# Local-attention scores from two full-height products per head, with the band mask as chunk rows in their free half

### What is the reference?

```python
def rmsnorm(x, g):
    r = lax.rsqrt(jnp.mean(x * x, axis=-1, keepdims=True) + EPS)
    return (x * r) * g

def swa_sink_attention(q, k, v, sinks):          # 8 query heads, 2 key heads of 64, after rotary
    # queries in blocks of 128; kb, vb: the block before and the block itself, 256 keys
    cq = (qpos // CHUNK)[:, :, None]             # CHUNK = 64
    ck = (kpos // CHUNK)[:, None, :]
    valid = (kpos[:, None, :] >= 0) & (ck <= cq) & (ck > cq - WINDOW_CHUNKS)   # WINDOW_CHUNKS = 2
    sc = jnp.einsum('bnqhgd,bnjhd->bnhgqj', qb, kb) * scale
    sc = jnp.where(valid[None, :, None, None], sc, -jnp.inf)
    m = jnp.maximum(jnp.max(sc, axis=-1, keepdims=True), sink)
    p = jnp.exp(sc - m)
    denom = jnp.sum(p, axis=-1, keepdims=True) + jnp.exp(sink - m)
    return jnp.einsum('bnhgqj,bnjhd->bnqhgd', p / denom, vb)

h = rmsnorm(x, g_mix_pre)
(fq, fk, fv, flog, sq, sk, sv, mq, glog) = jnp.split(h @ w_in, split_idx, axis=-1)
y_fox = fox_attention(fq, fk, fv, log_sigmoid(flog + b_fgate)) @ w_o_fox        # causal, 8 heads x 64
y_swa = swa_sink_attention(rope(sq), rope(sk), sv, sinks) @ w_o_swa             # the local branch
y_mem = memory_cross_attention(mq, rmsnorm(mem, g_mem), w_mem_kv) @ w_o_mem     # 4 heads x 128, 256 keys
gates = sigmoid(glog + b_branch)
merged = gates[0] * y_fox + gates[1] * y_swa + gates[2] * y_mem
x = x + rmsnorm(merged @ w_out, g_mix_post)
a, c = jnp.split(rmsnorm(x, g_ffn_pre) @ w_ffn_in, 2, axis=-1)
x = x + rmsnorm((silu(a) * c) @ w_ffn_out, g_ffn_post)
```

### What does the change do?

The local scores of one head become two products of 128 rows: `sq_both` holds the queries' high parts twice (rows 0 to 63 and 64 to 127), and `window_both` the keys' high parts above their low parts; `sq_low` holds the queries' low parts in its upper half and a sampled transpose of the mask in its lower half, and `window_high` the keys' high parts above rows of 0 and 1 that pick the chunk of each key. The mask product of each head is gone. To fill these tiles, the mask is turned too (a new turn `band`, with the copies on ScalarE and VectorE), the keys are copied in three ScalarE and two VectorE instructions of 64 rows, GpSimd fills `window_high`, and the queries are turned twice: `sq0` in unit 2 for unit 8, and `sq1` in unit 8 for unit 9. The memory queries (`mq`) get a place of their own in `k_raw`, and the tail loads wait for unit 9's scores rather than unit 8's.

```diff
@@ -60,6 +60,9 @@
 
 POOL_PIECES = (29, 32, 35)
 ACC = 3
+
+CHUNK = 64
+BAND_STEP = 4
 SCALE = {"fox": HD ** -0.5, "swa": HD ** -0.5, "mem": MD ** -0.5}
 UNITS = [("fox", h) for h in range(HEADS)] + [("swa", kv) for kv in range(2)] + [("mem", 0)]
 BRANCHES = ("fox", "swa", "mem")
@@ -339,8 +342,9 @@
         self.add("score", u)
         self.add("max", u)
         if u == 2:
+            self.turn("band")
             self.turn("sk")
-            self.turn("sq")
+            self.turn("sq0")
         self.outputs(u - 2)
         if u == 9:
             self.add("fox_read")
@@ -350,6 +354,8 @@
             if n == 0 and u > 0:
                 softmax()
             self.put(piece, lag=REFILL_LAG if u >= EARLY_UNITS or n < len(pieces) - 1 else None)
+            if (u, n) == (8, 1):
+                self.turn("sq1")
             if (u, n) == (9, 1):
                 self.turn("mq")
             if n == 0 and u == 0:
@@ -437,10 +443,11 @@
     const = lambda name: small[:, slice(*SMALL[name])]
     ident = const("ident")
     ident_bf, tri_bf = (sb(n, [P, P], BF16) for n in ("ident_bf", "tri_bf"))
-    band_bf = sb("band_bf", [P, 2 * P], BF16)
     ones = sb("ones", [P, P])
     root_diag = ones
+    band_nat = sb("band_nat", [P, P])
     minus_half = sb("minus_half", [P, 1])
+    sel = sb("sel", [P, HEADS], F32R)
     ssq, msq, rstd = (sb(n, [P, NB]) for n in ("ssq", "msq", "rstd"))
     mem_ssq, mem_msq, mem_rstd = (sb("mem_" + n, [P, 2]) for n in ("ssq", "msq", "rstd"))
     stat = sb("stat", [P, 16])
@@ -452,11 +459,13 @@
     queries = ExitStack()
     rstd_rows = sb("rstd_rows", [P, S], on=queries)
     key_bias = sb("key_bias", [P, S], F32R, on=queries)
-    sel = sb("sel", [P, HEADS], F32R, on=queries)
     q_nat = sb("q_nat", [P, HALF], on=queries)
     fq_hi = sb("fq_hi", [P, HEADS, P], F32R, on=queries)
     fq_lo = sb("fq_lo", [P, HEADS, P], F32R, on=queries)
     k_raw = sb("k_raw", [P, 2, HALF], on=queries)
+    mq_nat = k_raw[:, 0, :]
+
+    window_high = sb("window_high", [P, 2, 2 * P], F32R, on=queries)
 
     diag = k_raw[:].rearrange("p h (a n) -> p h a n", a=4)
     mem_diag = k_raw[:, 1, 0:N_MEM].rearrange("p (a n) -> p a n", a=2)
@@ -502,8 +511,8 @@
     heads = ExitStack()
     km_hi, km_lo = (sb(n, [P, MEM_HEADS, N_MEM], F32R, "right", heads) for n in ("km_hi", "km_lo"))
     vm_hi, vm_lo = (sb(n, [P, 2, MEM_HEADS, MD], F32R, "right", heads) for n in ("vm_hi", "vm_lo"))
-    sq_hi, sq_lo = (sb(n, [P, 4, P], F32R, "right", heads) for n in ("sq_hi", "sq_lo"))
-    sk_hi, sk_lo = (sb(n, [P, 2 * P], F32R, "right", heads) for n in ("sk_hi", "sk_lo"))
+    sq_both, sq_low = (sb(n, [P, 4, P], F32R, "right", heads) for n in ("sq_both", "sq_low"))
+    window_both = sb("window_both", [P, 2, 2 * P], F32R, "right", heads)
     sv = sb("sv", [P, 2, 2, 2, HD], F32R, "right", heads)
     heads.close()
 
@@ -561,7 +570,8 @@
     bias_cleared, bias_hi_done, bias_ready = sem("key_bias_cleared"), sem("key_bias_hi_done"), sem("key_bias_ready")
     k_done, k_hi_done, k_lo_done = sem("k_done"), sem("k_hi_done"), sem("k_lo_done")
     sk_kept, sv_hi_done, sv_lo_done = (sem(n) for n in ("sk_kept", "sv_hi_done", "sv_lo_done"))
-    sk_rope, sq_rope = sem("sk_rope"), sem("sq_rope")
+    sk_rope, sq_rope, chunks_set, window_kept = (
+        sem(n) for n in ("sk_rope", "sq_rope", "chunks_set", "window_kept"))
     scored, maxed, sink_topped, negated = (sem(n) for n in ("scored", "maxed", "sink_topped", "negated"))
     sink_added, sink_exped, exped, summed = (sem(n) for n in ("sink_added", "sink_exped", "exped", "summed"))
     inverted, normed, pv_done, pv_low, pv_rows, pv_kept = (
@@ -656,10 +666,16 @@
     def turn_source(name):
 
         cut = lambda t, i: t[:, P * i:P * (i + 1)]
-        if name in ("fq", "sq", "mq"):
+        if name == "fq":
             return [cut(q_nat, i) for i in range(4)]
+        if name == "mq":
+            return [cut(mq_nat, i) for i in range(4)]
+        if name == "band":
+            return [band_nat[:]]
         if name == "sk":
             return [sk_cos[:, t, :, :].rearrange("p a d -> p (a d)") for t in range(2)]
+        if name.startswith("sq"):
+            return [cut(q_nat, i) for i in range(4)]
         if name.startswith("merged"):
             return [cut(merged, 4 * int(name[-1]) + i) for i in range(4)]
         if name.startswith("x1_"):
@@ -671,11 +687,8 @@
 
     def turn_target(name):
 
-        if name in ("sq", "mq"):
-            pair = {"sq": (sq_hi, sq_lo), "mq": (mq_hi, mq_lo)}[name]
-            return [t[:].rearrange("p a n -> p (a n)") for t in pair]
-        if name == "sk":
-            return sk_hi[:], sk_lo[:]
+        if name == "mq":
+            return [t[:].rearrange("p a n -> p (a n)") for t in (mq_hi, mq_lo)]
         if name.startswith("u"):
             return [t[:, int(name[1:]) % 2, :, :].rearrange("p a n -> p (a n)") for t in (uT_hi, uT_lo)]
         half = int(name[-1])
@@ -699,7 +712,9 @@
 
         if name in ("fq", "mq"):
             return freed(plan.group_of[name][0])
-        if name == "sq":
+        if name == "band":
+            return ready, 5
+        if name.startswith("sq"):
             return sq_rope, 4
         if name == "sk":
             return sk_rope, 4
@@ -730,7 +745,7 @@
             elif slots[n] in heads_places:
                 sp.wait_ge(pv_done, len(UNITS))
             elif slots[n] in tail_places:
-                sp.wait_ge(scored, len(UNITS) - 2)
+                sp.wait_ge(scored, len(UNITS) - 1)
                 sp.wait_ge(km_lo_done, 2)
                 sp.wait_ge(turned, made("mq"))
             elif slots[n] >= RAW_SLOTS:
@@ -785,7 +800,8 @@
                     act.wait_ge(early_loaded, 16)
                     copy(ident_bf[:], const("ident"), ready)
                     copy(tri_bf[:], const_early("tri"), ready)
-                    copy(band_bf[:], const_early("band"), ready)
+                    copy(band_nat[:].rearrange("p (a c) -> p a c", a=2),
+                         const_early("band")[:, ::BAND_STEP].unsqueeze(1).to_broadcast([P, 2, CHUNK]), ready)
                     copy(sel[:], const("sel"), ready)
                     act.wait_ge(wf_ready, 1)
                     copy(wf[:, :, 0:HEADS], const_early("w_flog").rearrange("p (k h) -> p k h", k=KD), wf_hi_done)
@@ -822,8 +838,8 @@
                 if name == "sq":
                     act.wait_ge(turned, made("fq"))
                 if name == "mq":
-                    act.wait_ge(turned, made("sq"))
-                act.activation(q_nat[:], bank(g), ACT.Identity, scale=rstd[:, OWN:OWN + 1])\
+                    act.wait_ge(km_lo_done, 2)
+                act.activation(mq_nat if name == "mq" else q_nat[:], bank(g), ACT.Identity, scale=rstd[:, OWN:OWN + 1])\
                     .then_inc(acc_freed[g % ACC], 1)
             elif kind == "k_keep":
                 b, h, g = a
@@ -881,7 +897,7 @@
                 u, = a
                 act.wait_ge(pv_done, u + 1)
                 if u == 0:
-                    act.wait_ge(turned, made("sq"))
+                    act.wait_ge(turned, made("sq0"))
                 if UNITS[u][0] == "mem":
                     act.wait_ge(pv_kept, u)
                     copy(oT_hi[:, 2, :, :].rearrange("p a n -> p (a n)"), pv_ps[:], pv_low)
@@ -902,6 +918,27 @@
                         for half in range(2):
                             last = act.activation(fq_hi[HD * half:HD * (half + 1), odd::2, :],
                                                   turned_queries(n)[HD * odd:HD * (odd + 1), :, :], ACT.Copy)
+                    last.then_inc(turn_hi, 1)
+                    continue
+                whole = turn_ps[:, n % 2, :]
+                if name == "band":
+
+                    act.activation(sq_low[HD:2 * HD, 0:2, :], whole[HD:2 * HD, 0:P].unsqueeze(1).to_broadcast([HD, 2, P]),
+                                   ACT.Copy).then_inc(turn_hi, 1)
+                    continue
+                if name == "sk":
+                    for rows, kv in ((0, 0), (0, 1), (1, 1)):
+                        last = act.activation(window_both[HD * rows:HD * (rows + 1), kv, :],
+                                              whole[HD * kv:HD * (kv + 1), 0:2 * P], ACT.Copy)
+                    last.then_inc(turn_hi, 1)
+                    continue
+                if name.startswith("sq"):
+                    kv = int(name[-1])
+                    if kv:
+                        act.wait_ge(scored, HEADS + 1)
+                    for rows in range(2):
+                        last = act.activation(sq_both[HD * rows:HD * (rows + 1), :, :].rearrange("p a n -> p (a n)"),
+                                              whole[HD * kv:HD * (kv + 1), :], ACT.Copy)
                     last.then_inc(turn_hi, 1)
                     continue
                 target = turn_target(name)[0]
@@ -1123,7 +1160,7 @@
                 branch, n = UNITS[u]
                 dve.wait_ge(pv_low, u + 1)
                 if u == 0:
```

(40 more changed lines are left out.)

### What did one profiled run look like?

How to read it: one execution, slowest core, us unless ns; L and a number is a source line. 1 busy time by engine, 2 the same in 40 slices (tenths; PEclk the granted TensorE clock), 3 DMA queues, 4 the chain that set the end, 5 groups by cost and what they waited for, 6 DMA issues and landing times.

```text
span 391.9 us, 4868 instructions; the slowest of 8 cores (385.6 to 391.9 us)
## 1 busy us (share of the span) xinstructions
PE 367.3 (94%) x1742; PEld 297.8 (76%) x1742; DVE 301.2 (77%) x358; ACT 256.1 (65%) x364; POOL 60.2 (15%) x59
## 2 busy tenths in 40 slices
PE   7599999999999879999999979999889999999994
PEld 7488878888888668988767758887677888888873
DVE  3656432856775967877799969989999999989983
ACT  1567521774455887867766983876569777677771
POOL 1378300000041440000223006000021000000001
PEclk9599999999999999999999995999999999999998
DMA  6999530560332486645639999999999999999911
GB/s 160 318 344 321 195 110 0 159 218 0 97 144 82 129 255 207 217 158 160 218 97 294 258 218 311 297 329 341 339 319 318 320 344 336 312 320 331 365 80 55
DMA packets 25544, 88.91 MB, mean 227 GB/s; under 512 B 2984, under 2 KB 3240, under 8 KB 25512
## 3 DMA queue, kind: packets, MB, share of 16 engines
q1 hardware_dynamic: 23616, 84.42, 66.5%
q10 hardware_dynamic: 1904, 4.18, 4.4%
HBM read 88.06 MB, written 0.52 MB: 226 GB/s over the span
## 4 chain that ended last, share of the span: by engine, by line
PE 51%; DVE 21%; DMA 11%; ACT 8%; issue 7%; ACTq 0%; SPq 0%; DVEq 0%; POOLq 0%; POOL 0%
DVE w_lo L979 8%; PE acc L1455 7%; PE acc L1449 7%; DMA gate_bias<-in_b_branch 7%; PE acc L1452 6%; PE acc L390 5%; PE acc L391 5%; PE acc L392 5%; DMA raw<-in_weights 4%; PE wide L1432 3%; PE wide L1431 3%; PE wide L1437 3%; ACT w_hi L750 3%; PE turn_ps L1535 2%; DVE top L1084 2%
## 5 line engine op out<-in xcount | busy, mean ns | idle before, releaser
L979 DVE TENSOR_TENSOR w_lo<-raw,w_hi 128x1024 fp32r<-128x1024 f32 x54 | 68.0, 1279 | 15.1 <-ACT w_hi L750 14.7
L979 DVE TENSOR_TENSOR w_lo<-raw_keys,w_hi 128x1024 fp32r<-128x1024 f32 x49 | 61.7, 1282 | 3.8 <-ACT w_hi L750 3.1
L750 ACT ACTIVATE w_hi<-raw 128x1024 fp32r<-128x1024 f32 x56 | 57.6, 1055 | 8.1 <-DMA raw<-in_weights 7.6
L750 ACT ACTIVATE w_hi<-raw_keys 128x1024 fp32r<-128x1024 f32 x50 | 51.3, 1054 | 2.7 <-PE acc L1455 2.7
L390 PE MATMUL acc<-w_hi,xg 128*128 128x512 f32 (+1 forms) x80 | 31.3, 391 | 6.5 <-DVE w_lo L979 6.5
L391 PE MATMUL acc<-w_lo,xg 128*128 128x512 f32 (+1 forms) x80 | 30.9, 387 | 0.0
L392 PE MATMUL acc<-w_hi,xg 128*128 128x512 f32 (+1 forms) x80 | 30.8, 385 | 0.0
L979 DVE TENSOR_TENSOR w_lo<-raw_heads,w_hi 128x1024 fp32r<-128x1024 f32 x24 | 28.2, 1218 | 1.3 <-ACT w_hi L750 1.1
L1449 PE MATMUL acc<-w_hi,hT_hi 128*128 128x512 f32 x88 | 28.7, 407 | 0.0
L1455 PE MATMUL acc<-w_lo,hT_hi 128*128 128x512 f32 x88 | 27.7, 396 | 0.0
L1455 PE MATMUL acc<-w_lo,xg 128*128 128x512 f32 x72 | 23.8, 412 | 3.5 <-DVE w_lo L979 3.5
(11 more groups left out here) (236 smaller groups left out, 869.7 us busy)
## 6 DMA issues: line engine op xcount, KB each, us to landing
raw<-in_weights SPq DMA_DIRECT2D x56, 512.0 KB, 9.3
raw_keys<-in_weights SPq DMA_DIRECT2D x50, 512.0 KB, 18.6
raw_heads<-in_weights SPq DMA_DIRECT2D x24, 512.0 KB, 19.0
raw_tail<-in_weights SPq DMA_DIRECT2D x10, 512.0 KB, 19.1
raw<-in_x_rows SPq DMA_DIRECT2D x8, 512.0 KB, 13.7
x_in<-in_x_blocks SPq DMA_DIRECT2D x6, 512.0 KB, 13.9
gate_bias<-in_b_branch ACTq DMA_DIRECT2D x6, 256.0 KB, 9.1
x_in<-in_x_blocks SPq DMA_DIRECT2D x4, 256.0 KB, 10.5
```

The lines of the kernel that those rows point to most:

```text
L750: act.activation(out, in_, ACT.Copy).then_inc(signal, 1)
L979: dve.tensor_tensor(out, whole, f32(high), ALU.subtract).then_inc(signal, 1)
```

### How fast was the old version?

| what | value |
|---|---|
| time, median of 2 runs (lowest to highest) | 392.09 us (391.0 to 393.19) |
| the profiled execution: its time, and span of its slowest core | 393.73 us, 391.9 us |
| spans of the 8 cores | 385.6 to 391.9 us |
| mean granted TensorE clock, the slowest core (2) and the fastest (0) | 0.970, 0.995 |
| busy, share of the span: TensorE, VectorE, ScalarE, GpSimd | 94%, 77%, 65%, 15% |
| local scores, unit 8 and unit 9 | from 186.88 and from 197.38 us |
| chain that ended last: TensorE, VectorE, DMA, ScalarE, issue | 51%, 21%, 11%, 8%, 7% |

### Did it help?

The kernel now needs 0.69% more time.

The changed kernel takes 394.94 us (median of 32 runs), the kernel before 392.96 us in the same comparison (31 runs). The ratio is 1.0069, 95% interval 1.0047 to 1.0091: slower by 0.7%, about 2.7 us, where 0.3 us faster was forecast.

What follows compares the result with a forecast made beforehand. Gapless TensorE was taken to set the pace where the change acts: -4 us of products, +1.75 in unit 2, +0.5 of turns, +1.5 of waiting in unit 8, about nothing passed on: -0.3 us, 391.8 us, range 388 to 396.

Steps and rivals of the forecast that it cites:

- Where the change acts TensorE has no gap: TensorE is busy without a break from about 150 to 205 us, so cheaper products save 4 us in units 8 and 9.
- The first saving just pays unit 2 back: TensorE carries unit 2's added waiting on to unit 8, where some 2 us saved on products just offset it.
- The added wait in unit 2: A third turn in two banks, with more ScalarE and VectorE copies behind unit 2's maximum, adds 1.5 to 2 us of waiting.
- In unit 8, sq1 (the second turn of the local queries) turns the second saving into a wait: Unit 9's scores start near 200 instead of 197.4 us and end about when they did, so its 2 us are lost.
- A wait of 17 us for gate_bias absorbs what is left: Later the chain waits 16.97 us for gate_bias on full DMA queues; a microsecond gained on TensorE shortens this little.
- -4 for the products: Cheaper local products save some 2 us of TensorE in each of units 8 and 9, 4 us in all.
- +1.75 in unit 2: Extra waiting in unit 2 from the third turn and its copies, entered in the sum as 1.75 us.
- +0.5 for turns: The new turn sq1 in unit 8 needs 0.5 us on TensorE.
- +1.5 of waiting in unit 8: In unit 8 sq1's low part stands behind two weight splits that VectorE ends late, adding 1.5 us of waiting.

### Why was the prediction wrong?

A unit is one step of attention: TensorE makes its scores, VectorE takes their row maximum, ScalarE their exponentials, and each unit's maximum starts behind the one before. Distances below are between such starts, as medians over the 8 cores of one profiled execution per kernel.

**Main cause, shown.** The 4 us of TensorE time that the change saves in units 8 and 9 lie off the path, and what it adds is paid: about 2.2 us of waiting on TensorE in unit 2, and 0.9 us in units 8 and 9 (0.2 us in VectorE's queue, and 0.6 us on the seven cores whose TensorE ran at its lower clock there). With the two cheap products per head alone, and the turns (transposes) and copies of the old kernel, the time was 391.31 us against 391.14, ratio 0.9996 (0.9978 to 1.0015), although unit 9's scores followed unit 8's after 8.54 us and not 10.50. From unit 7's maximum on, the path runs through VectorE and ScalarE: maximum, exponentials, the split of the memory values, the next maximum. Unit 7's maximum to unit 8's took 6.55 us before and 6.56 us after and in every variant, whatever TensorE did in between. TensorE had little lead at unit 8 before the change, 0.4 us on core 0; with the cheap products its lead there grew to 2.5 us and the maximum came no sooner.

**"Where the change acts TensorE has no gap", so 4 us saved count as 4 us: the step that failed.** The busy shares were read rightly, but an engine without gaps was taken for the one that sets the pace. In the stretch from unit 3 to unit 7 TensorE does carry a delay through undiminished (30.98 us before, 30.97 after). In units 8 and 9, where the saving falls, it does not. The chain of waits of before already showed it: its rows change from TensorE to ScalarE and VectorE at about 178 us on the slowest core, ahead of unit 8 (start, us, what):

```profile
177.12 0.89 PE turn_ps L1535 x8
...
178.56 1.21 ACT prob L869 x2
```

The Trainium skill, "Perfetto Trace Analysis", section "Optimization Strategies", says that when the matmul engine idles on others, those engines that block the critical path are to be optimized. Of the second half the trace is an example: VectorE and ScalarE blocked the path of these units. But TensorE did not idle on them before the change; on core 0 it was busy 17.95 of the 19 us from 186 to 205 us, so its idle time would not have given them away.

**"The first saving just pays unit 2 back": wrong, as a consequence.** The delay of unit 2 had reached unit 7's maximum before any saving came (from unit 2's maximum to unit 7's 39.2 us against 37.0), and so it was on VectorE's path already.

**The added wait in unit 2, forecast 1.5 to 2 us: right mechanism, too small.** From unit 2's maximum to unit 3's scores it measured 8.21 - 5.99 = 2.2 us (3.3 us at most, on one core). The chain was longer than the sum of the copies, because the mask's copy stands behind a maximum of 1.21 us while the queries' turn waits for its bank. With the mask turned two units later 1.45 us of it went, 0.74 us came back there, and the kernel took 392.56 us, ratio 1.0046 against 1.0069. The intervals of the two ratios overlap (1.0018 to 1.0074 and 1.0047 to 1.0091), so it is the traces that show this.

**"In unit 8, sq1 (the second turn of the local queries) turns the second saving into a wait": right, and half the story.** Unit 9's scores started 3.0 us later after unit 8's than before (13.51 for 10.50), and on seven of the eight cores partly or wholly at the lower clock. But without sq1 only 1.1 us came back at unit 10 (393.08 us, ratio 1.0059), since there was no second saving to be lost. The forecast charged 1.5 us of waiting plus 0.5 us of turns against a gain of 2 us; against the kernel before it cost 0.2 us on the way from unit 8's maximum to unit 9's and 0.6 us from there to unit 10's.

**"A wait of 17 us for gate_bias absorbs what is left": wrong.** The 16.97 us were the time from the transfer's issue to its landing, on the slowest core of one execution; VectorE itself waited only 2.94 us of them. On five of the eight cores of the kernel before, the third gate's sum, the step that waits for such a transfer, follows unit 10's maximum after 16.1 to 16.6 us, and on three after 17.5 to 19.1; in the changed kernel it does so after 16.1 us on six cores and 17.2 and 17.5 on two. There was no long wait to absorb a delay, and most of the 3.5 us at unit 10 went on to the end.

**The sum.** Forecast: -4 for the products, +1.75 in unit 2, +0.5 for turns and +1.5 of waiting in unit 8, rounded to -0.3 us. By the traces at unit 10: 0 for the products, +2.2 in unit 2 (more on three cores), and +0.2 and +0.6 in units 8 and 9 in place of the last two terms, together 3.0 us. The cores lost 3.0 to 4.2 us, 3.5 as their median; what is over arose on single cores between unit 1's maximum and unit 3's scores, where one to three cores of the kernel before and of most variants were late too. At the end the loss was about 2.7 us. Why that is 0.8 us under the figure at unit 10 is open: one execution of each kernel was profiled, and its last stretch was the longest in the kernel before (171.9 us against 170.3 to 171.1 in all others).

### What carries over to other kernels?

Before an engine's saved time is entered in a sum, find what starts the next step behind it: here the maximum, not the last product. If that instruction waits for its own engine's queue, cheaper products give nothing however full TensorE looks, and the quickest test is to run the cheap form alone, without the set-up that makes it right. A set-up step in a rotation of two buffers costs more than its own time (here 1.45 us for one transpose of 0.28 us and copies of 0.38 and 0.43 us): the step two places later waits for the whole queue ahead of its copy. That suggests a place where the copying engine has nothing long in front of it, which no run here tried; the one other place tried, again behind a maximum, still cost 0.74 us.

### What did the runs show of the hardware?

VectorE and GpSimd slow one another; a split here is the instruction that makes the low part of a 128x1024 weight piece. In the kernel before, core 0, a split on VectorE beside one on GpSimd took 3.40 us, and the split ahead of it 1.22 us:

```profile
195.53 1.22 DVE L979 TENSOR_TENSOR w_lo<-raw_keys,w_hi 128x1024 fp32r<-128x1024 f32 x1
196.44 2.55 POOL L1286 TENSOR_TENSOR w_lo<-raw,w_hi 128x1024 fp32r<-128x1024 f32 x1 [5.21 <-ACT w_hi L750]
196.67 3.40 DVE L979 TENSOR_TENSOR w_lo<-raw,w_hi 128x1024 fp32r<-128x1024 f32 x1
```

In the changed kernel sq1's copies hold ScalarE's next high part back, GpSimd starts later, and the same split keeps to 1.22 us:

```profile
197.16 1.22 DVE L1016 TENSOR_TENSOR w_lo<-raw,w_hi 128x1024 fp32r<-128x1024 f32 x1
...
198.41 0.69 DVE L1016 TENSOR_TENSOR sq_low<-turn_ps,sq_both 64x512 fp32r<-64x512 f32 x1
...
198.65 2.37 POOL L1342 TENSOR_TENSOR w_lo<-raw,w_hi 128x1024 fp32r<-128x1024 f32 x1 [6.57 <-ACT w_hi L765]
```

The 2.18 us that this split gets shorter pay for most of what sq1 costs VectorE there: its low part of 0.69 us, a wait of 1.17 us behind it for ScalarE's delayed high part, and 1.83 us for the next split, beside GpSimd in its turn. So unit 9's maximum moved by only 0.2 us. The Trainium skill, "SBUF — State Buffer", section "SBUF: two separate sides", calls the port pair of the two engines an exclusive lock for the length of an instruction, held by whichever starts first, and counts VectorE operations with two inputs in SBUF among those that need it when GpSimd's operation reads SBUF. By that rule the trace agrees: the 3.40 us are about the rest of GpSimd's 2.55 us and a split of 1.22 us (2.32 + 1.22 = 3.5). The other order shows in the kernel without sq1, core 0, where VectorE started first and GpSimd's split is the long one:

```profile
199.41 1.22 DVE L1014 TENSOR_TENSOR w_lo<-raw,w_hi 128x1024 fp32r<-128x1024 f32 x1
...
199.54 3.34 POOL L1340 TENSOR_TENSOR w_lo<-raw,w_hi 128x1024 fp32r<-128x1024 f32 x1 [5.20 <-ACT w_hi L763]
```

A tiny operation pays as well: in unit 8 of the kernel before, VectorE's step that takes the sink into the maximum, over 128x4 elements, took 1.39 us beside GpSimd's split, and 0.16 us in unit 9 without one. It stands on the path, in every kernel of this case.

TensorE's clock fell near two short waits, though not on every core that had them. In the changed kernel, core 0, TensorE idled 2.34 and 1.98 us, and the mean granted clock over 186 to 205 us was 0.91; in the kernel before it was 1.00. The columns are the window, the busy us and instructions of TensorE products, TensorE weight loads, VectorE, ScalarE and GpSimd, then granted clock, DMA share and GB/s. The kernel before, core 0:

```profile
186.00:205.00 19.00, 17.95 (x101) 14.13 (x102) 16.86 (x25) 14.33 (x34) 4.92 (x2) 1.00 0.49 156
```

The same window and core of the changed kernel:

```profile
186.00:205.00 19.00, 14.68 (x82) 12.69 (x81) 15.48 (x26) 14.48 (x29) 4.75 (x2) 0.91 0.49 174
```

In it the products of unit 9 ran at the lower of the two levels, 1.2 GHz: 0.21 us apart and not 0.12. But with the mask turned later, core 0 had the same two waits (2.33 and 1.98 us) and kept 1.00 over the window, so these waits alone do not settle when the clock falls.

Where it fell on unit 7's eight output products, it cost 0.6 us. The changed kernel, core 0:

```profile
201.09 1.82 PE L1462 MATMUL pv_ps<-pt,v 128*128 128x256 f32 x8
...
203.44 1.09 ACT L765 ACTIVATE pt<-turn_ps 128x512 fp32r<-128x512 f32 x2
...
204.41 0.48 ACT L885 ACTIVATE prob<-wide,neg 128x256 f32<-128x256 f32 x1
```

The products took 1.82 us, against 1.11 us for unit 6's at the full clock; the turn and ScalarE's copy `pt` came behind them, and unit 9's first exponential behind that copy, at 204.41 us, though VectorE had its input ready at 203.76. Of the 16 cores with sq1 (the changed kernel, and that with the mask turned later) nine ran these products in 1.82 to 1.91 us, and exactly these show 12.2 us from unit 9's maximum to unit 10's; the other seven ran them in about 1.1 us and show 11.6, as the kernel before does. Both kinds occur in both kernels, seven and one in the first, two and six in the second. No run held the clock up by itself, so that the lower clock is the cause rests on this agreement and on the rows above.
